# Moving the low-part weight split from VectorE to GpSimd in a hybrid decoder block

## The chip, the cores and the metric

The kernel runs on one core of one Trainium2 chip. The metric is the device time of one execution in microseconds; three runs of the kernel before gave 488.75, 488.77 and 489.01.

The engines are called as in the profile: PE is TensorE, PEld its weight loads, ACT is ScalarE, DVE is VectorE, POOL is GpSimd, SP issues the DMAs.

## The reference

One layer of a decoder block over 512 tokens of width 1024. A combined input projection of the normalised input feeds three head groups (a gated linear recurrence "RG-LRU" after a short convolution, an attention in three branches "NSA", a forgetting attention "FOX"); each is gated by its own path, and one output projection maps them back.

```python
def hybrid_layer(x, norm_g, w_in, w_out, ...):
    h = rmsnorm(x, norm_g)
    proj = jnp.einsum('bsd,de->bse', h, w_in)
    (lru_u, lru_z, nsa_q, nsa_kc, nsa_vc, nsa_ks, nsa_vs, nsa_kw, nsa_vw, nsa_gl, nsa_z,
     fox_q, fox_k, fox_v, fox_fl, fox_z) = jnp.split(proj, IN_OFFSETS, axis=-1)
    y_lru = rglru_group(lru_u, lru_z, ...)
    y_nsa = nsa_group(nsa_q, nsa_kc, nsa_vc, nsa_ks, nsa_vs, nsa_kw, nsa_vw, nsa_gl, nsa_z, ...)
    y_fox = fox_group(fox_q, fox_k, fox_v, fox_fl, fox_z, ...)
    y = jnp.concatenate([y_lru, y_nsa, y_fox], axis=-1)
    return x + jnp.einsum('bse,ed->bsd', y, w_out)
```

Queries and keys are RMS-normalised per head of 64 channels.

## The kernel before

**The projections.** Both projections are computed from float32 data split in two parts, high and low. The weights come as 51 chunks of 128 x 1024 (39 of the input projection, in the order of the list `CHUNKS`, and 12 of the output projection). Chunk `c` passes through three steps on three queues:

1. SP loads it into one of three `raw` buffers (`load_w`, which first waits for `wl_ready` of chunk `c-3`).
2. ACT copies it as the high part into one of four `wh` buffers (`split`, line 447), when the projection that used the buffer is done.
3. DVE subtracts the high part from the raw chunk, which gives the low part `wl` (`split_low`, line 713: one instruction of 128 x 1024 with both inputs in SBUF).

PE then does three matmuls for each of the eight slices of the contraction: high x high, low x high, high x low (`project`, lines 1058 to 1060). The input `x` is split likewise (`xh` on ACT, `xl` on DVE, line 929), and its squares, whose mean gives the norm, are taken by DVE (line 925) and, for three of eight slices, by POOL (line 423).

**The order.** Each engine's instructions are written out by hand as a loop over the chunks, and semaphores tie the engines together. In loop `c`, ACT first makes the seeds of the previous chunk's normalisation (`norm_seeds`, lines 455 to 458), then splits chunk `c+3`, squares the new projection (line 479), and rounds the previous chunk's normalised result (`norm_high`, line 523). DVE evacuates projection `c` from PSUM (`evac`, line 691), does the normalisation of chunk `c-1` (`after`, lines 730 to 737), then such parts of the recurrence and the compressed branch as are due, and as the last thing of the loop `split_low(c+3)`. PE computes the mean of squares of chunk `c-1` in the middle of projection `c` (`head_mean`, line 1069), so it needs ACT's square by then. Three PSUM banks take the projections in turn.

**The stages.** Recurrence projections `u` with convolution (line 702) and gates (lines 1077, 1078); keys, compressed keys and values and queries of NSA with the tails of the recurrence (`lru_tail`, lines 773 to 778); value projections with tokens on partitions, read from PSUM by ACT (line 537); four `zl` projections with the compressed attention between them (lines 828 to 852, 1104 to 1123); the NSA attention; the FOX queries, keys and values; four `zn` projections; the FOX attention; four `zf` projections (lines 864, 870, 1002, 1007); the output projection (lines 1282 to 1284) and the stores. In the two attentions there is no weight split.

**POOL** has little to do in the kernel before: memsets, three squares of `x`, and eight products of 128 x 512 for the recurrence (lines 429 and 434), in a loop over the chunk number that only orders them.

Of the kernel before, what the change touches and what calls it, by code (L numbers as in the profile page):

```python
# [18 lines left out]
F32 = mybir.dt.float32  # L19
# [3 lines left out]
ALU = mybir.AluOpType  # L23
# [5 lines left out]
KT = D // P  # L29
# [10 lines left out]
ET = D_MIX // P  # L40
# [8 lines left out]
N_IN = len(CHUNKS)  # L49
N_STREAM = N_IN + ET  # L50
# [5 lines left out]
RAW, HL = 3, 4  # L56
AHEAD = 3
# [33 lines left out]
def program(nc, xT, x_tok, w_in, w_out, chan, const, lru_w, cmp_w, out):  # L91
    ctx = ExitStack()
    with ctx:
# [3 lines left out]
        def sb(name, shape, dt=F32, where=ctx):  # L97
            return where.enter_context(nc.sbuf_tensor(name, shape, dt))


        raw = sb("raw", [P, RAW, D])
        wh = sb("wh", [P, HL, D], F32R)
        wl = sb("wl", [P, HL, D], F32R)
# [92 lines left out]
        wh_ready, wl_ready, w_used = sem("wh_ready"), sem("wl_ready"), sem("w_used")  # L196
# [212 lines left out]
        @block.gpsimd  # L409
        def _(pool):  # L410
            nc.gpsimd.memset(ones[:, :], 1.0).then_inc(ones_ready, 1)
            nc.gpsimd.memset(eps1[:, :], EPS)
            nc.gpsimd.memset(half_eps[:, 0:1], -0.5 * EPS)
            nc.gpsimd.memset(half_eps[:, 1:2], -32 * EPS)
            nc.gpsimd.memset(eps64[:, :], 64 * EPS)
            nc.gpsimd.memset(one1[:, :], 1.0)
            nc.gpsimd.memset(c_parts[:, :], 0.0)
            nc.gpsimd.memset(k_cmp[:, :, :], 0.0)
            nc.gpsimd.memset(v_cmp[:, :, :], 0.0)
            nc.gpsimd.memset(v_blocks[:, :, :], 0.0).then_inc(small_consts, 1)  # L420
            for k in POOL_SQUARES:
                pool.wait_ge(x_loaded[k], 16)
                nc.gpsimd.tensor_tensor(pool_square(k), x_raw[:, k, :], x_raw[:, k, :], ALU.mult).then_inc(x_sq_pool, 1)
            for c in range(N_STREAM):
                j = c - AHEAD - 1
                if 0 <= j < LRU_T:

                    pool.wait_ge(lru_sig, 2 * j + 2)
                    nc.gpsimd.tensor_tensor(ig[:, j, :], ig[:, j, :], xc[:, j, :], ALU.mult).then_inc(lru_ix, 1)
                j = c - AHEAD - 1 - LRU_T  # L430
                if 0 <= j < LRU_T:
                    pool.wait_ge(lru_sqrt, j + 1)
                    pool.wait_ge(lru_ix, j + 1)
                    nc.gpsimd.tensor_tensor(ig[:, j, :], ig[:, j, :], u_pad[:, j, 0:SEQ],
                                            ALU.mult).then_inc(lru_ixs, 1)
# [219 lines left out]
        def _(dve):  # L655
# [50 lines left out]
                        else:  # L706
                            ins.then_inc(conv_done, 1)

            def split_low(c):
                if c >= N_STREAM:  # L710
                    return
                dve.wait_ge(wh_ready, c + 1)
                dve.tensor_tensor(wl[:, c % HL, :], raw[:, c % RAW, :], wh[:, c % HL, :].bitcast(F32),  # L713
                                  ALU.subtract).then_inc(wl_ready, 1)

            def lru_output(j):

                dve.wait_ge(zl_sig, j + 1)
# [200 lines left out]
            for k in range(KT):  # L919
                dve.wait_ge(x_loaded[k], 16)  # L920
                if k in VECTOR_SQUARES:
                    i = VECTOR_SQUARES.index(k)
                    if i >= 2:
                        dve.wait_ge(x_sq_used, VECTOR_SQUARES[i - 2] + 1)
                    dve.tensor_tensor(qr[:, i % 2, :], x_raw[:, k, :], x_raw[:, k, :], ALU.mult).then_inc(x_sq, 1)
                if k == 0:
                    dve.wait_ge(chan_loaded, 16)
                dve.wait_ge(xh_ready, k + 1)
                dve.scalar_tensor_tensor(xl[:, k, :], x_raw[:, k, :], ch("norm_g", k), xh[:, k, :].bitcast(F32),
                                         ALU.mult, ALU.subtract).then_inc(xl_ready, 1)  # L930
                if k == KT // 2 + 1:
                    split_low(0)
            split_low(1)

            dve.wait_ge(const_loaded, 16)
            dve.tensor_copy(ident_b[:, :], ident)
# [14 lines left out]
            dve.wait_ge(std_ready, 1)  # L951
            dve.reciprocal(rstd_bc[:, :], rstd_bc[:, :]).then_inc(rstd_ready, 1)
            dve.wait_ge(rstd_ready, 1)
            split_low(2)
            for c in range(NSA_END):
                if CHUNKS[c][0] == "zl":
                    cmp_probs(CHUNKS[c][1])
                before(c)

                if c == AT["kc", 0]:  # L960
                    dve.wait_ge(rstd_T, 1)
                    dve.tensor_copy(rstd_col[:, :], AUX_B[:, :].rearrange("p (t c) -> p t c", t=NT)[:, :, 0])\
                       .then_inc(rcol_ready, 1)
                if c == AT["vc", 0]:
                    branch_gates()
                    log_sigmoid()
                if c == AT["ks", 0]:
                    pair_pe(0)
                if c == AT["nq", 0]:
                    cmp_out(0)  # L970
                    pair_pe(1)
                if c == AT["nq", 2]:
                    cmp_out(1)
                if c == AT["vn", 0]:
                    cmp_values()
                if c >= 1:
                    after(c - 1)
                for i, step in enumerate(TAIL_AT):
                    if step == c:
                        lru_tail(i // 2, i % 2)  # L980
                if c == AT["nq", 3]:
                    cmp_norm()
                if CHUNKS[c][0] == "zl":
                    cmp_transposed(CHUNKS[c][1])
                split_low(c + AHEAD)
            attention(0, NSA_UNITS)
            for c in range(NSA_END, FOX_END):
                before(c)
                after(c - 1)
                if c == FIRST_Z + 1:  # L990
                    forget_gates()
                if CHUNKS[c][0] == "zn" and c < FOX_END - 1:
                    z_times_o(c)
                split_low(c + AHEAD)
            attention(NSA_UNITS, UNITS)
            dve.wait_ge(s_ready, UNITS)
            for c in range(FOX_END, N_IN):
                i = c - FIRST_Z
                evac(c)
                z_times_o(c)  # L1000
                dve.wait_ge(yh_ready, split_outputs(LRU_T + i))
                dve.tensor_tensor(yl[:, LRU_T + i, :], qr[:, i % 2, :], yh[:, LRU_T + i, :].bitcast(F32),
                                  ALU.subtract).then_inc(yl_ready, 1)
                for e in older_outputs(i):
                    dst, src = output_tile(e)
                    dve.wait_ge(yh_ready, split_outputs(e))
                    dve.tensor_tensor(dst(yl), src, dst(yh).bitcast(F32), ALU.subtract).then_inc(yl_ready, 1)
                split_low(c + AHEAD)
            for e in range(ET):
                split_low(N_IN + e + AHEAD)  # L1010
            dve.wait_ge(res_loaded, 16)
            for n, t in enumerate(OUT_ORDER):
                for half in range(2):
# [352 lines left out]
```

## Time and profile before

| | us |
|---|---|
| median of 3 runs | 488.77 |
| the profiled execution | 488.75 |
| its span | 486.6 |
| outside the span | 2.15 |

The profile shows one execution. Its page gives the busy time of each engine, the busy share in 40 equal slices, the chain of work that ended last, and the costliest groups of instructions with the idle time before them. A timeline has one line for each instruction, or for several of one line in a row (x3: three). The first number is the start in microseconds from the span's start, the second the duration, and the bracket at the end tells how long the engine sat idle before and what released it.

### The profile page before, as it was taken

How to read it: one execution, taken by the hardware profiler on the slowest of the kernel's cores; microseconds unless marked ns; L12 is line 12 of the kernel's file. 1: busy time of each engine (PE TensorE's matmuls, PEld its weight loads, DVE VectorE, ACT ScalarE, POOL GpSimd, SP SyncE). 2: the span in 40 equal slices, each digit the busy share in tenths (PEclk: the TensorE clock that was granted, in tenths of full speed). 3: DMA queues.
4: the chain of work that ended last, by engine and by line, in shares of the span. 5: the costliest groups of instructions: out<-in, count | busy, mean ns of one | idle time of the engine just before them, and what ended most of it. 6: DMA issues, size and time to landing. Idle time of an engine off the chain costs nothing.

```text
span 486.6 us, 7134 instructions
## 1 busy us (share of the span) xinstructions
PE 466.6 (96%) x2632; PEld 383.0 (79%) x2632; DVE 320.7 (66%) x584; ACT 250.1 (51%) x472; POOL 16.8 (3%) x25
## 2 busy tenths in 40 slices
PE   5899999999779999999999999999999999899997
PEld 2576777778668799999987797888799987688885
DVE  4977479877977978878736873757966547722204
ACT  4656684767354765555517874851655535312200
POOL 3012230000000000000000000000000000000000
PEclk9999999999959999999999999999999999999999
DMA  7732234431121200000002224461300002742004
GB/s 253 289 95 79 92 83 131 119 96 50 71 97 43 88 0 2 1 2 2 0 1 88 80 71 153 109 195 44 129 2 2 1 1 86 288 144 86 1 0 172
DMA packets 12961, 39.55 MB, mean 81 GB/s; under 512 B 1792, under 2 KB 2048, under 8 KB 12672
## 3 DMA queue, kind: packets, MB, share of 16 engines
q1 hardware_dynamic: 12928, 39.11, 24.7%
q8 instruction: 21, 0.34, 0.3%
q14 instruction: 12, 0.10, 0.1%
HBM read 32.81 MB, written 2.10 MB: 72 GB/s over the span
## 4 chain that ended last, share of the span: by engine, by line
PE 81%; DVE 12%; ACT 3%; issue 2%; DMA 1%; POOL 0%; SPq 0%; DVEq 0%; ACTq 0%
PE bank L1058 10%; PE bank L1060 10%; PE bank L1059 10%; PE bank L1167 10%; PE bank L1153 6%; PE bank L1282 4%; PE bank L1284 4%; PE bank L1283 4%; PE bank L1141 4%; PE bank L1145 3%; DVE wl L713 2%; PE bank L1069 2%; PE bank L1195 2%; PE bank L1038 2%; PE bank L1040 2%
## 5 line engine op out<-in xcount | busy, mean ns | idle before, releaser
L1058 PE MATMUL bank<-xh,wh 128*128 128x512 f32 (+1 forms) x264 | 113.6, 430 | 0.0
L1060 PE MATMUL bank<-xh,wl 128*128 128x512 f32 (+1 forms) x264 | 105.2, 398 | 0.0
L1059 PE MATMUL bank<-xl,wh 128*128 128x512 f32 (+1 forms) x264 | 104.7, 396 | 0.0
L713 DVE TENSOR_TENSOR wl<-raw,wh 128x1024 fp32r<-128x1024 f32 x51 | 63.1, 1241 | 32.6 <-ACT wh L447 32.1
L447 ACT ACTIVATE wh<-raw 128x1024 fp32r<-128x1024 f32 x51 | 53.2, 1049 | 34.0 <-PE bank L1284 33.2
L555 ACT ACTIVATE probs<-bank,negmax 128x128 f32<-128x128 f32 (+1 forms) x96 | 50.2, 526 | 37.5 <-DVE negmax L905 30.6
L905 DVE TENSOR_REDUCE negmax<-bank 128x1 f32<-128x128 f32 (+1 forms) x96 | 45.7, 488 | 25.2 <-PE bank L1145 23.3
L1059 PEld LDWEIGHTS bank<-xl,wh 128*128 128x128 f32 (+1 forms) x264 | 49.7, 188 | 15.1 <-issue 3.9
L1058 PEld LDWEIGHTS bank<-xh,wh 128*128 128x128 f32 (+1 forms) x264 | 49.8, 189 | 15.0 <-issue 4.0
L1060 PEld LDWEIGHTS bank<-xh,wl 128*128 128x128 f32 (+1 forms) x264 | 49.6, 188 | 12.7
L1153 PE MATMUL bank<-cst,probs 128*128 128x128 f32 x240 | 42.5, 275 | 1.0 <-ACT probs L555 1.0
L1167 PE MATMUL bank<-v_nsa,pT 128*128 128x64 f32 x320 | 42.6, 264 | 0.0
L1167 PEld LDWEIGHTS bank<-v_nsa,pT 128*128 128x128 f32 x320 | 40.7, 191 | 1.2
L1282 PE MATMUL bank<-wh,yh 128*128 128x512 f32 x96 | 38.1, 397 | 2.4 <-DVE qr L691 2.4
L1283 PE MATMUL bank<-wl,yh 128*128 128x512 f32 x96 | 38.0, 396 | 0.0
L1284 PE MATMUL bank<-wh,yl 128*128 128x512 f32 x96 | 38.0, 396 | 0.0
L913 DVE COPY pT<-bank 128x128 f32<-128x128 f32 (+2 forms) x72 | 30.1, 418 | 1.7 <-PE bank L1153 1.5
L1153 PEld LDWEIGHTS bank<-cst,probs 128*128 128x128 f32 x240 | 28.6, 142 | 2.5 <-ACT probs L555 1.8
L1038 PE MATMUL bank<-wh,xh 128*128 128x256 f32 x96 | 28.4, 296 | 1.3 <-ACT v_nsa L537 1.3
L691 DVE TENSOR_TENSOR qr<-bank,rstd_bc 128x512 f32<-128x512 f32 (+1 forms) x23 | 15.8, 687 | 20.8 <-PE bank L1060 20.8
L1040 PE MATMUL bank<-wh,xl 128*128 128x256 f32 x96 | 26.9, 281 | 0.0
L1039 PE MATMUL bank<-wl,xh 128*128 128x256 f32 x96 | 26.9, 281 | 0.0
(198 smaller groups left out, 770.3 us busy)
## 6 DMA issues: line engine op xcount, KB each, us to landing
raw<-in_w_in SPq DMA_DIRECT2D x39, 512.0 KB, 3.4
raw<-in_w_out SPq DMA_DIRECT2D x12, 512.0 KB, 3.5
x_raw<-in_xT SPq DMA_DIRECT2D x8, 256.0 KB, 6.9
x_res<-in_x_tok SPq DMA_DIRECT2D x1, 2048.0 KB, 8.6
out_y<-y_out SPq DMA_DIRECT2D x8, 256.0 KB, 2.1
cmp_w_sb<-in_cmp_w SPq DMA_DIRECT2D x1, 1024.0 KB, 10.6
kh_fox<-kh_fox SPq DMA_DIRECT2D x8, 128.0 KB, 2.4
kl_fox<-kl_fox SPq DMA_DIRECT2D x8, 128.0 KB, 2.4
```

The costliest lines, as they stand in the source:

```text
L447: act.activation(wh[:, c % HL, :], raw[:, c % RAW, :], ACT.Copy).then_inc(wh_ready, 1)
L555: act.activation(probs[:, u % P_RING, 0:n], SCORE[u % S_RING][:, 0:n], ACT.Exp, bias=negmax[:, u % M_RING:u % M_RING + 1], accum_out=rsum[ ...
L713: dve.tensor_tensor(wl[:, c % HL, :], raw[:, c % RAW, :], wh[:, c % HL, :].bitcast(F32), ALU.subtract).then_inc(wl_ready, 1)
L905: dve.tensor_reduce(negmax[:, s % M_RING:s % M_RING + 1], SCORE[s % S_RING][:, 0:n], AX.X, ALU.max, negate=True).then_inc(max_ready, 1)
L1058: pe.matmul(dst, hi, xh[:, k, :], start=(k == 0), stop=False)
L1059: pe.matmul(dst, hi, xl[:, k, :], start=False, stop=False)
L1060: mm = pe.matmul(dst, lo, xh[:, k, :], start=False, stop=(k == KT - 1))
L1153: mm = pe.transpose(PT[u % PTB][:, cols], probs[:, u % P_RING, cols], ident)
L1167: mm = pe.matmul(OUT[v % 2][:, t * HD:(t + 1) * HD], pT[:, u % PT_RING, j * P:(j + 1) * P], val[:, j, :], start=(j == 0), stop=(j == t))
L1282: pe.matmul(dst, yh[:, e, toks], wh[:, c % HL, cols], start=(e == 0), stop=False)
L1283: pe.matmul(dst, yh[:, e, toks], wl[:, c % HL, cols], start=False, stop=False)
L1284: mm = pe.matmul(dst, yl[:, e, toks], wh[:, c % HL, cols], start=False, stop=(e == ET - 1))
```

## The change

The 51 subtractions that give `wl` leave DVE's program and go into POOL's. There each stands at the head of POOL's loop over the chunks, behind a wait for `wh_ready` of its chunk, and ahead of the recurrence products of that loop, which were POOL's only work there. The instruction, its operands and its semaphore are the same; the engine that runs it is another. On DVE the seven call sites and the helper are gone.

```diff
--- before.py
+++ after.py
@@ -422,6 +422,9 @@
                 pool.wait_ge(x_loaded[k], 16)
                 nc.gpsimd.tensor_tensor(pool_square(k), x_raw[:, k, :], x_raw[:, k, :], ALU.mult).then_inc(x_sq_pool, 1)
             for c in range(N_STREAM):
+                pool.wait_ge(wh_ready, c + 1)
+                nc.gpsimd.tensor_tensor(wl[:, c % HL, :], raw[:, c % RAW, :], wh[:, c % HL, :].bitcast(F32),
+                                        ALU.subtract).then_inc(wl_ready, 1)
                 j = c - AHEAD - 1
                 if 0 <= j < LRU_T:
 
@@ -706,13 +709,6 @@
                         else:
                             ins.then_inc(conv_done, 1)
 
-            def split_low(c):
-                if c >= N_STREAM:
-                    return
-                dve.wait_ge(wh_ready, c + 1)
-                dve.tensor_tensor(wl[:, c % HL, :], raw[:, c % RAW, :], wh[:, c % HL, :].bitcast(F32),
-                                  ALU.subtract).then_inc(wl_ready, 1)
-
             def lru_output(j):
 
                 dve.wait_ge(zl_sig, j + 1)
@@ -928,9 +924,6 @@
                 dve.wait_ge(xh_ready, k + 1)
                 dve.scalar_tensor_tensor(xl[:, k, :], x_raw[:, k, :], ch("norm_g", k), xh[:, k, :].bitcast(F32),
                                          ALU.mult, ALU.subtract).then_inc(xl_ready, 1)
-                if k == KT // 2 + 1:
-                    split_low(0)
-            split_low(1)
 
             dve.wait_ge(const_loaded, 16)
             dve.tensor_copy(ident_b[:, :], ident)
@@ -951,7 +944,6 @@
             dve.wait_ge(std_ready, 1)
             dve.reciprocal(rstd_bc[:, :], rstd_bc[:, :]).then_inc(rstd_ready, 1)
             dve.wait_ge(rstd_ready, 1)
-            split_low(2)
             for c in range(NSA_END):
                 if CHUNKS[c][0] == "zl":
                     cmp_probs(CHUNKS[c][1])
@@ -982,7 +974,6 @@
                     cmp_norm()
                 if CHUNKS[c][0] == "zl":
                     cmp_transposed(CHUNKS[c][1])
-                split_low(c + AHEAD)
             attention(0, NSA_UNITS)
             for c in range(NSA_END, FOX_END):
                 before(c)
@@ -991,7 +982,6 @@
                     forget_gates()
                 if CHUNKS[c][0] == "zn" and c < FOX_END - 1:
                     z_times_o(c)
-                split_low(c + AHEAD)
             attention(NSA_UNITS, UNITS)
             dve.wait_ge(s_ready, UNITS)
             for c in range(FOX_END, N_IN):
@@ -1005,9 +995,6 @@
                     dst, src = output_tile(e)
                     dve.wait_ge(yh_ready, split_outputs(e))
                     dve.tensor_tensor(dst(yl), src, dst(yh).bitcast(F32), ALU.subtract).then_inc(yl_ready, 1)
-                split_low(c + AHEAD)
-            for e in range(ET):
-                split_low(N_IN + e + AHEAD)
             dve.wait_ge(res_loaded, 16)
             for n, t in enumerate(OUT_ORDER):
                 for half in range(2):
```

## Rows read from the trace of the kernel before

**Rows 1.** Page, parts 1 and 2: busy us and share; granted clock in tenths, by slice.

```profile
PE 466.6 (96%) x2632; PEld 383.0 (79%) x2632; DVE 320.7 (66%) x584; ACT 250.1 (51%) x472; POOL 16.8 (3%) x25
...
PEclk9999999999959999999999999999999999999999
```

**Rows 2.** Page, part 5: a cost group; busy us, mean ns, idle before, releaser.

```profile
L713 DVE TENSOR_TENSOR wl<-raw,wh 128x1024 fp32r<-128x1024 f32 x51 | 63.1, 1241 | 32.6 <-ACT wh L447 32.1
```

**Rows 3.** Who waited for whom: total us, times, longest.

```profile
PE bank L1113 <- DVE qr L843: 4.7, 1, 4.7
...
PE bank L1282 <- DVE qr L691: 2.4, 1, 2.4
...
PE bank L1038 <- ACT v_nsa L537: 1.3, 1, 1.3
```

**Rows 4.** Five-microsecond stretches: busy us (instructions) by engine, granted clock, DMA.

```profile
135.00:140.00 5.00, 3.30 (x13) 3.12 (x14) 4.49 (x11) 4.23 (x5) 0.00 (x0) 0.50 0.19 64
...
140.00:145.00 5.00, 5.00 (x14) 3.86 (x14) 4.18 (x11) 2.65 (x3) 0.00 (x0) 0.54 0.32 104
...
345.00:350.00 5.00, 4.33 (x35) 3.42 (x34) 4.81 (x11) 4.41 (x12) 0.00 (x0) 1.00 0.63 207
```

**Rows 5.** GpSimd instructions of line 434: duration ns min/median/max, first and last start.

```profile
L434 POOL TENSOR_TENSOR ig<-ig,u_pad x4: 1085/1194/2284, 59.3 to 63.9; 128x512 f32<-128x512 f32 x4
```

**Rows 6.** Timeline of POOL: start us, us, instruction, idle before.

```profile
39.87 1.30 POOL L429 TENSOR_TENSOR ig<-ig,xc 128x512 f32<-128x512 f32 x1 [3.68 <-ACT ig L490]
```

**Rows 7.** Timeline of DVE: without and with POOL beside it.

```profile
31.57 2.32 DVE L702 SCALAR_TENSOR_TENSOR xc<-u_pad,chn,xc 128x512 f32<-128x512 f32 x3 [0.89 <-ACT xc L467]
...
38.38 3.34 DVE L702 SCALAR_TENSOR_TENSOR xc<-u_pad,chn,xc 128x512 f32<-128x512 f32 x3 [0.88 <-ACT xc L467]
...
59.37 2.32 DVE L713 TENSOR_TENSOR wl<-raw,wh 128x1024 fp32r<-128x1024 f32 x1
```

**Rows 8.** Timeline of DVE, the start.

```profile
11.69 2.38 DVE L929 SCALAR_TENSOR_TENSOR xl<-x_raw,chn,xh 128x512 fp32r<-128x512 f32 x2
...
16.39 0.68 DVE L925 TENSOR_TENSOR qr<-x_raw 128x512 f32<-128x512 f32 x1
```

**Rows 9.** Timeline of ACT, the start.

```profile
14.75 1.06 ACT L447 ACTIVATE wh<-raw 128x1024 fp32r<-128x1024 f32 x1 [0.30 <-DMA raw<-in_w_in]
```

**Rows 10.** Timeline of PE, the gates of the third LRU tile.

```profile
43.92 1.02 PE L1077 MATMUL bank<-xc,lru_w_sb 128*128 128x512 f32 x2
```

**Rows 11.** Groups by line, DVE alone, 64 to 133 us.

```profile
L713 DVE TENSOR_TENSOR wl<-raw,wh 128x1024 fp32r<-128x1024 f32 x9 | 10.8, 1214 | 0.1
```

**Rows 12.** Timeline of DVE, two evacuations that waited.

```profile
87.78 0.69 DVE L691 TENSOR_TENSOR qr<-bank,rstd_bc 128x512 f32<-128x512 f32 x1 [1.21 <-PE bank L1060]
...
104.90 0.69 DVE L691 TENSOR_TENSOR qr<-bank,rstd_bc 128x512 f32<-128x512 f32 x1 [0.90 <-PE bank L1060]
```

**Rows 13.** Timeline of DVE, one key/query normalisation.

```profile
265.46 0.68 DVE L730 TENSOR_TENSOR work<-work,bank 128x512 f32<-128x512 f32 x1
...
266.17 0.69 DVE L731 SCALAR_TENSOR_TENSOR std<-work,std 128x512 f32<-128x512 f32 x1
...
266.90 0.75 DVE L732 SCALAR_TENSOR_TENSOR qr<-qr,chn,std 128x512 f32<-128x512 f32 x1
```

**Rows 14.** Timeline of ACT, the same normalisation and the next.

```profile
265.24 1.05 ACT L447 ACTIVATE wh<-raw 128x1024 fp32r<-128x1024 f32 x1
...
267.68 1.28 ACT L523 ACTIVATE q_fox<-qr 64x512 fp32r<-64x512 f32 x2 [0.87 <-DVE qr L732]
...
269.21 0.69 ACT L455 ACTIVATE std<-bank,eps 128x512 f32<-128x512 f32 x1 [0.24 <-PE bank L1069]
...
271.70 1.05 ACT L447 ACTIVATE wh<-raw 128x1024 fp32r<-128x1024 f32 x1
```

**Rows 15.** Timeline of ACT, reads of the next token-major projection.

```profile
285.35 0.82 ACT L537 ACTIVATE v_fox<-bank,rstd_col 128x256 f32<-128x256 f32 x2
...
287.20 0.47 ACT L537 ACTIVATE v_fox<-bank,rstd_col 128x256 f32<-128x256 f32 x1 [1.03 <-PE bank L1040]
```

## The prediction

> **What bounds the kernel now.** I read the page first. PE is busy for 466.6 of 486.6 us and its clock is full in all but one slice [rows 1]: the kernel is bound by TensorE, and DVE, at 66%, matters only where PE waits for it. The step that moves is 51 instructions of 1.24 us, 63.1 us of DVE time [rows 2], and most of that is hidden. The list of waits shows where it isn't: 4.7 us at line 1113, where the compressed attention of the first tile is late, 2.4 us at line 1282 ahead of the output projection, 1.3 us behind ACT's read of the NSA values [rows 3]; a stretch ahead of the FOX attention lacks 0.67 us of PE [rows 4]. The table of stretches adds a second cost at the 4.7 us wait: after it PE runs at a granted clock of 0.50 and 0.54 [rows 4], the lower level of 1.2 GHz. At half clock 3.3 us of work lost about 1.65 us, and in the next stretch 0.46 x 5.0 = 2.3 us were lost, 3.9 in all; as the first of these instructions also wait for DVE's copies I count 3.4.
>
> So a change that only freed DVE could win about ten microseconds. The question is what the same subtraction costs on POOL, and what it does to DVE from there.
>
> **What one subtraction costs on POOL.** No row shows 128 x 1024 there. At 128 x 512 with two SBUF inputs POOL took 1.08 us back to back [rows 5] and 1.30 us alone [rows 6]. Twice these is 2.2 to 2.6 us; I take 2.4 (1.30 for the first half, 1.08 for the second). The Trainium skill ("GPSIMD Engine Reference", Performance versus the Vector engine) has 4497 ns for 2048 columns; an estimate from that page is 2.25 us. POOL has time for this: projections follow each other at 5.6 us and more, and the low part is made about three chunks ahead. No matmul should wait for `wl` itself.
>
> **What it does to DVE.** Three chained convolution instructions take 2.32 us when POOL is idle and 3.34 when POOL's product of 39.87 falls among them; a subtraction that takes 1.2 us elsewhere takes 2.32 at 59.37, where four POOL products start [rows 5 to 7]. So a DVE instruction with two SBUF inputs stands still for 1.0 to 1.1 us beside a POOL instruction of 1.1 to 1.3. One of double length should hold it up for 1.0 + 1.08 = 2.1 us. Ends of this price: 0, if POOL's longer instruction gave way in the middle, and 2.4, its whole length. I take 2.1, since the three meetings on DVE in these rows all cost nearly the whole instruction. The Trainium skill ("SBUF — State Buffer", Who interferes with whom) calls it an exclusive lock for the whole instruction, and also says that a DVE instruction with at most one SBUF input passes freely. The first half agrees with the 1.0 us above; no row has a DVE instruction with a PSUM input beside POOL. In my sum evacuations (line 691) and line 730 pass freely; blocked too, they would add at most a few tenths, as POOL's requests mostly fall elsewhere.
>
> The price is thus: DVE loses a 1.2 us instruction and gains a 2.1 us standstill, at a moment that ACT sets, for POOL starts when `wh` is ready. Now by stages.
>
> *Start.* PE's first projection waits for the squares of slices 6 and 7; the last ends at 16.39 + 0.68 = 17.07 [rows 8]. Of the two early `wl` only the first stands ahead of it (-1.2). POOL is ready with the first at 12.7 (end of its last square) and with the second at 15.81 [rows 9], so both meet DVE's chain of two-input squares and `xl`: +4.2. Sum +3.0. If neither met it: -1.2.
>
> *Recurrence.* The third convolution ends at 38.38 + 3.34 = 41.72 [rows 7], its gates start on PE at 43.92 [rows 10]: 2.2 us of cover for a block of 2.1. I take 0 (bound: 2 if the cover of one tile is short).
>
> *64 to 133 us.* Here DVE is nearly without a gap and PE's waits of 4.7 and 1.3 us depend on it. Nine `wl` leave, 1.21 us each [rows 11]; two of them were followed by a wait anyway, so 7 x 1.21 = 8.5 us count. Nine come on POOL: 9 x 2.1 = 18.9, less 0.8 for one that falls partly beside an evacuation. Three of POOL's own products (line 434, now queued behind the `wl` of chunks 9 to 11 and so moved from an idle time of DVE into its tails) add 3 x 1.0. The idle times of 1.21 and 0.90 absorb 2.1 [rows 12]. So the first compressed tile is late by 18.1 + 3.0 - 8.5 - 2.1 = 10.5 us. But PE's stall ahead of the NSA values then grows from 1.3 to 5 or more. The clock falls there, in a time that DVE bounds, and has risen again by line 1113: the 3.4 us are saved. Sum +7.1.
>
> *zl projections.* A DVE loop is as long as PE's, 7.8 us. The `wl` leaves (1.2), POOL's comes among two-input ratios and scalings, where a 1.2 us part of its 2.1 shows: 0.
>
> *FOX queries and first key.* This is the part with no DVE shortage. A loop of dependencies runs seeds (ACT), lines 730 to 732 (DVE, 2.2 us), line 523 (ACT, 1.3), the next seeds (2.5): 271.70 - 269.21 = 2.5 and 6.0 in all, under PE's 6.46 a chunk (271.70 - 265.24) [rows 13, 14]. The split stands right behind the seeds; its end, 1.05 us later, calls POOL while line 731 runs, and line 732 then stands still for 2.1. The loop becomes 8.1: over three periods of 6.46 and one of 6.2 it loses 3 x 1.64 + 1.9 = 6.8 us. ACT's reads of the values come behind it; PE needs the first of them only when its third tile is done, 1.4 us later (287.20 against 285.35 + 0.4) [rows 15]. Sum +5.4.
>
> *FOX keys 1 to 3.* Two such periods: 1.6 + 1.9 - 1.4 = +2.1.
>
> *zn and zf projections.* The gap of 0.67 [rows 4] goes: -0.6. In zf, three loops each drop 1.2 us and take about 1.0 (2.1, less an evacuation and a wait for ACT): -0.7 of the 2.4 [rows 3].
>
> *Attentions and output projection.* No split in the first; in the second PE takes 5.6 us a chunk against 2.4 on POOL: 0. SP's loads wait for `wl` of three chunks before and come later by at most 1.2 us with one chunk's time to spare.
>
> Sum: 3.0 + 0 + 7.1 + 0 + 5.4 + 2.1 - 0.6 - 0.7 = +16.3. The profiled execution took 488.75 us, 2.15 us outside its span, 0.02 from the median: 505.1, so 505.
>
> **The rivals.**
>
> *No contention that counts (478).* The DVE side is simply relieved: -1.2 at the start, -3.4 at line 1113 (1.2 for chunk 15, 2.3 for chunks 16 and 17, less 0.1) and -3.4 for the clock, -0.7 and -1.7 at the two later gaps: -10.4, 478.4. Against it stand three meetings in which DVE was held up. Chance 0.12.
>
> *POOL gives way (492).* DVE holds its place when its instructions are back to back, and POOL runs mostly in the 0.7 to 0.9 us in which DVE waits for ACT; half of the blocks disappear. Halfway between the two sums: (-10.4 + 16.3) / 2 = +3, 492. For it speaks POOL's longest instruction, 2284 ns against 1085, which waited for DVE [rows 5]. Chance 0.18.
>
> *The contention is dearer (515).* The pause of PE between the squares of slices 5 and 6 grows from 2 us to almost 5, like the one that cost the clock before: +3.4; the clock at line 1113 isn't saved: +3.4; POOL takes 2.6 rather than 2.4, on some 17 blocks: +3.4. Together 515.3. It decides from a pause of about 4.7 us on [rows 3]. Chance 0.22.
>
> **How the numbers follow.** The forecast has 0.48, with its own range of 499 to 512. The three others have 0.12, 0.18 and 0.22. Range for eight in ten: 490 to 518, which leaves out the first rival and the far end of the last. Under 0.2%, about 1 us, this kernel's time can't be told from no change. Faster: 0.12, and the low edge of "gives way" 0.02, so 0.14. Same: 0.04. Slower: 0.82.
>
> **What would show it.** Right: POOL's instructions of 2.2 to 2.6 us; line 732 at 2.8 us instead of 0.75 in nearly every normalisation; the mean of squares (line 1069) late in FOX; the first projection 3 us later; PE's wait for the NSA values at 5 us or more. DVE's busy time would fall by less than half of the 63 us. Wrong: line 732 at 0.75 with POOL beside it, or PE waiting for `wl` itself, which would make POOL's own length the cause and not the port; or a line 1113 that comes earlier than at 136.7 us.

## The result: 4.7% slower

| | us | runs |
|---|---|---|
| kernel before | 488.89 (488.75 to 489.80) | 4 |
| kernel after | 512.53 (511.00 to 513.17) | 4 |

The ratio is 1.0474, its 95% interval 1.0455 to 1.0494. The forecast was 505 in a range of 490 to 518. The profiled executions have spans of 486.6 and 511.8 us: 25.2 us to explain, of which the forecast had 16.3.

Lines move with the diff: 713 is now 426 (on POOL), 732 is 728, 843 is 839, 1113 is 1100, 1069 is 1056, 1282 is 1269, 925 is 921, 1195 is 1182.

The page of the kernel after, its parts 1 and 2 (busy us and share; granted clock in tenths, 40 slices), 4 (the chain) and 5 (cost groups):

```profile
PE 474.5 (93%) x2632; PEld 387.1 (76%) x2632; DVE 315.1 (62%) x533; ACT 250.0 (49%) x472; POOL 144.3 (28%) x76
...
PEclk9799998999796999999999999999999999999999
...
PE 62%; DVE 25%; ACT 7%; issue 4%; DMA 1%; SPq 0%; ACTq 0%; DVEq 0%
...
L426 POOL TENSOR_TENSOR wl<-raw,wh 128x1024 fp32r<-128x1024 f32 x51 | 128.8, 2530 | 323.3 <-ACT wh L450 323.3
...
L728 DVE SCALAR_TENSOR_TENSOR qr<-qr,chn,std 128x512 f32<-128x512 f32 x14 | 32.5, 2321 | 0.5
```

Read these against [rows 1, 2]. DVE gave away 51 instructions of 63.1 us and is busy for only 5.6 us less: 57.5 us have gone into longer instructions. The largest part, 22 us, is in line 728: it took 0.75 us [rows 13] and now takes 2.32 on average (11 of the 14 take 2.73 to 2.77, three still 0.75). Nobody had given it more work. DVE's part of the chain that ended last is 25%, against 12% before. The clock, which dipped in one slice, is now low at the start and around 125 to 160 us, with a smaller dip in the slice that ends at 90 us.

The list of waits of the kernel after (total us, times, longest), to be held against [rows 3]:

```profile
PE bank L1182 <- DVE qr L921: 11.1, 5, 4.7
PE bank L1056 <- ACT sq L482: 8.2, 6, 2.6
PE bank L1100 <- DVE qr L839: 7.1, 3, 6.1
PE bank L1025 <- ACT v_fox L540: 2.3, 2, 1.2
PE bank L1025 <- ACT v_nsa L540: 1.7, 1, 1.7
...
PE bank L1269 <- DVE qr L694: 1.1, 1, 1.1
...
PE bank L1064 <- DVE xc L705: 0.5, 1, 0.5
```

The wait for the squares stands in the list of the kernel before too, so 4.6 us of the 11.1 are new:

```profile
PE bank L1195 <- DVE qr L925: 6.5, 2, 4.5
```

PE waits for nothing that POOL makes: no line names `wl`. It waits for DVE, and in line 1056 (the mean of squares, a new entry) for an ACT that DVE kept waiting. To place the loss, the same instruction of both traces is compared, here DVE's evacuation of a projection (start before, start after):

| up to | before | after | shift | shift forecast |
|---|---|---|---|---|
| last square of `x` | 16.39 | 19.30 | +2.9 | +3.0 |
| end of the recurrence projections | 51.38 | 57.39 | +6.0 | +3.0 |
| first compressed tile starts (line 828, now 824) | 132.65 | 147.96 | +15.3 | +13.5 |
| last `zl` projection | 163.93 | 181.97 | +18.0 | +10.1 |
| FOX, last key but two | 295.71 | 319.69 | +24.0 | +15.5 |
| first `zn` projection | 326.49 | 353.09 | +26.6 | +17.6 |
| last `zn` projection | 344.55 | 371.14 | +26.6 | +17.0 |
| last `zf` projection | 414.84 | 440.09 | +25.3 | +16.3 |

### The profile page after: what moved, and what is told of

The parts are those of the page before. It is cut to its first block, busy times and chain, and to the rows that moved or that the text cites. A ratio compares the mean times of both kernels' runs of the same rounds, so it can differ in the third digit from the quotient of the medians.

```text
span 511.8 us, 7133 instructions
## 1 busy us (share of the span) xinstructions
PE 474.5 (93%) x2632; PEld 387.1 (76%) x2632; DVE 315.1 (62%) x533; ACT 250.0 (49%) x472; POOL 144.3 (28%) x76
## 4 chain that ended last, share of the span: by engine, by line
PE 62%; DVE 25%; ACT 7%; issue 4%; DMA 1%; SPq 0%; ACTq 0%; DVEq 0%
PE bank L1154 9%; PE bank L1045 7%; PE bank L1046 7%; PE bank L1047 7%; PE bank L1140 5%; DVE qr L728 5%; PE bank L1269 4%; PE bank L1271 4%; PE bank L1270 4%; PE bank L1128 4%; PE bank L1132 3%; DVE std L727 2%; DVE kv_pe L786 2%; DVE work L726 2%; PE bank L1129 1%
## 5 line engine op out<-in xcount | busy, mean ns | idle before, releaser
L426 POOL TENSOR_TENSOR wl<-raw,wh 128x1024 fp32r<-128x1024 f32 x51 | 128.8, 2530 | 323.3 <-ACT wh L450 323.3
L1045 PE MATMUL bank<-xh,wh 128*128 128x512 f32 (+1 forms) x264 | 114.9, 435 | 0.0
L1045 PEld LDWEIGHTS bank<-xh,wh 128*128 128x128 f32 (+1 forms) x264 | 50.5, 191 | 15.5 <-issue 4.1
L1003 DVE TENSOR_TENSOR y_out<-bank,x_res 128x512 f32<-128x512 f32 x8 | 5.5, 691 | 57.3 <-PE bank L1271 57.3
L1025 PE MATMUL bank<-wh,xh 128*128 128x256 f32 x96 | 30.2, 314 | 4.1 <-ACT v_fox L540 2.3
L728 DVE SCALAR_TENSOR_TENSOR qr<-qr,chn,std 128x512 f32<-128x512 f32 x14 | 32.5, 2321 | 0.5
## 6 DMA issues: line engine op xcount, KB each, us to landing
cmp_w_sb<-in_cmp_w SPq DMA_DIRECT2D x1, 1024.0 KB, 10.7
```

The source lines that it names most:

```text
L426: nc.gpsimd.tensor_tensor(wl[:, c % HL, :], raw[:, c % RAW, :], wh[:, c % HL, :].bitcast(F32), ALU.subtract).then_inc(wl_ready, 1)
L728: dve.scalar_tensor_tensor(qr[:, n % 2, :], qr[:, n % 2, :], ch(GAIN[kind]), std[:, :], ALU.mult, ALU.mult).then_inc(normed, 1)
L1045: pe.matmul(dst, hi, xh[:, k, :], start=(k == 0), stop=False)
```

## What the timelines show

**The pattern.** Timeline of the kernel after, DVE and then POOL, one FOX query normalisation (start us, duration, instruction, idle before):

```profile
285.16 0.69 DVE L726 TENSOR_TENSOR work<-work,bank 128x512 f32<-128x512 f32 x1 [1.06 <-ACT bank L461]
285.88 0.69 DVE L727 SCALAR_TENSOR_TENSOR std<-work,std 128x512 f32<-128x512 f32 x1
286.61 2.74 DVE L728 SCALAR_TENSOR_TENSOR qr<-qr,chn,std 128x512 f32<-128x512 f32 x1
...
286.18 2.62 POOL L426 TENSOR_TENSOR wl<-raw,wh 128x1024 fp32r<-128x1024 f32 x1 [5.51 <-ACT wh L450]
```

POOL starts at 286.18, while line 727 runs, and ends at 288.80. Line 728 begins at 286.61 and ends at 289.35, 0.55 us after POOL. Line 727 reads two SBUF tiles as well, but had begun before POOL and takes its usual 0.69 us: here the one that starts second is held. This is the 2.1 us standstill of the forecast, nearly to the tenth (2.74 - 0.75 = 2.0). All eight FOX normalisations show 2.74 to 2.77.

**The start.** DVE, then PE, kernel after:

```profile
11.74 4.29 DVE L925 SCALAR_TENSOR_TENSOR xl<-x_raw,chn,xh 128x512 fp32r<-128x512 f32 x2
15.95 0.68 DVE L921 TENSOR_TENSOR qr<-x_raw 128x512 f32<-128x512 f32 x1
16.55 2.83 DVE L925 SCALAR_TENSOR_TENSOR xl<-x_raw,chn,xh 128x512 fp32r<-128x512 f32 x1
19.30 0.68 DVE L921 TENSOR_TENSOR qr<-x_raw 128x512 f32<-128x512 f32 x1
...
16.68 1.12 PE L1182 MATMUL bank<-qr,ones 128*128 128x512 f32 x2 [2.79 <-DVE qr L921]
20.04 2.08 PE L1182 MATMUL bank<-qr,ones 128*128 128x512 f32 x2 [2.23 <-DVE qr L921]
```

Two low parts of `x` stand still beside POOL's first two instructions (12.68 and 16.01). The last square is 2.9 us late, as forecast. But PE now pauses twice, 2.79 and 2.23 us with 1.12 us of work between, and its clock goes down. Stretches of 5 us of the kernel after (busy us of PE, PEld, DVE, ACT, POOL, each with its instructions; granted clock, DMA share, GB/s):

```profile
15.00:20.00 5.00, 1.12 (x2) 0.30 (x2) 5.00 (x5) 2.22 (x2) 3.29 (x2) 0.83 0.58 212
20.00:25.00 5.00, 4.96 (x10) 3.25 (x11) 4.39 (x11) 2.58 (x3) 1.14 (x1) 0.50 0.60 205
...
150.00:155.00 5.00, 0.93 (x5) 0.93 (x6) 4.27 (x7) 2.95 (x4) 2.34 (x1) 0.64 0.08 13
155.00:160.00 5.00, 5.00 (x16) 4.25 (x16) 3.71 (x9) 3.17 (x5) 0.18 (x1) 0.50 0.26 95
160.00:165.00 5.00, 5.00 (x19) 3.96 (x19) 3.27 (x6) 1.05 (x1) 2.50 (x1) 0.83 0.30 87
```

In the kernel before, PE was granted 1.00 in both of the first two stretches. The shift grows from 2.9 to 6.0 by the third projection and stays there through the recurrence. PE's timeline divides these 3.1 us. The last matmul of the second projection starts at 34.35 us instead of 29.06, so at +5.3: 2.4 us are the slower clock. The rest, 0.7 us, is no clock: the third instruction of the first convolution (line 705) takes 2.77 us instead of 0.75 beside POOL's instruction of 31.82 to 34.62, and PE's gates wait 0.5 us for it (line 1064), starting at 35.22 instead of 29.29. One execution of each kernel was profiled, and the clock of the start also varies without the change: in two runs below (chunks 38 and later on POOL, and the last one), whose start is that of the kernel before, PE paused for 2.0 us ahead of the last squares and was granted 0.66 from 15 to 20 us. The last three rows are the compressed tile: the lower level of 1.2 GHz comes behind the pause there too, just as in [rows 4].

**The compressed tile.** Kernel after, DVE, then POOL:

```profile
151.50 2.52 DVE L839 TENSOR_TENSOR qr<-qr,cmp_stat 128x256 f32<-128x256 f32 x1
...
160.30 0.42 DVE L835 TENSOR_REDUCE cmp_stat<-qr 128x8 f32<-128x256 f32 x1
160.76 1.78 DVE L836 TENSOR_SCALAR cmp_stat<-cmp_stat 128x8 f32<-128x8 f32 x1
...
151.40 2.34 POOL L426 TENSOR_TENSOR wl<-raw,wh 128x1024 fp32r<-128x1024 f32 x1 [5.89 <-ACT wh L450]
159.82 2.68 POOL L426 TENSOR_TENSOR wl<-raw,wh 128x1024 fp32r<-128x1024 f32 x1 [6.08 <-ACT wh L450]
```

Two things that the forecast did not have. The low part of chunk 18 comes exactly at the last instruction ahead of PE's wait (line 839, 2.52 us for work of 0.42). And line 836, which has a single input in SBUF and takes 0.17 us alone, ends at 162.54, together with POOL's instruction at 162.50. So an instruction with one SBUF input can be held too. The reduce of line 835, also with one input, runs beside the same POOL instruction in its usual 0.42. The Trainium skill ("SBUF — State Buffer", Who interferes with whom) draws the line in the same place: `copy`, `cast` and `tensor_scalar` can contend for the shared port where a 2-port mode applies, while `tensor_reduce` does not on trn2. These rows agree for the two kinds; that such a mode was in use here, no row shows.

## The experiments

Ratios are against the kernel before, with their 95% intervals. A "shift" is again the start of the same DVE instruction against the kernel before.

### POOL writes the buffer without reading

```diff
-nc.gpsimd.tensor_tensor(wl[:, c % HL, :], raw[:, c % RAW, :], wh[:, c % HL, :].bitcast(F32),
-                        ALU.subtract).then_inc(wl_ready, 1)
+nc.gpsimd.memset(wl[:, c % HL, :].bitcast(F32), 0.0).then_inc(wl_ready, 1)
```

> The kernel after, with each of POOL's 51 subtractions replaced by one memset of the same 128 x 1024 tile to zero, with the same wait and semaphore (the low part of the weights is left out). A memset writes SBUF and reads nothing. Theory (DVE stands still while a POOL instruction that reads SBUF runs): nothing is left but DVE's relief, 478 us (475 to 482), line 728 at 0.75 us everywhere. Rival (the loss comes from POOL's place in the order: waits on wh, products queued behind, wl later): most of the loss stays, 500 us or more.

Measured: 477.94 us (477.45 to 479.56), ratio 0.9765 (0.9738 to 0.9791). From the page, and from the timelines of DVE and POOL in a query normalisation:

```profile
PE 464.3 (97%) x2632; PEld 381.4 (80%) x2632; DVE 264.2 (55%) x533; ACT 250.1 (52%) x472; POOL 63.5 (13%) x76
...
260.10 0.75 DVE L727 SCALAR_TENSOR_TENSOR qr<-qr,chn,std 128x512 f32<-128x512 f32 x1
...
259.56 0.96 POOL L426 MEMSET wl<- 128x1024 f32 x1 [5.50 <-ACT wh L449]
```

The run leaves the low part of the weights out. The order of the work, the semaphores and DVE's program are those of the kernel after; POOL's reads are gone, and with them some 1.5 us of each instruction's length. The scaling keeps its 0.75 us beside the memset, DVE's busy time is 56 us below that of the before kernel, and the time falls to the 478 of the rival without contention. So POOL's place in the order, its waits for `wh_ready` and the missing DVE instructions cost nothing; the whole loss of the change, and 11 us of gain besides, hang on POOL's subtraction itself. As the memset is also shorter (0.96 against 2.4 us), this run alone doesn't tell reading from length. That a writer of any length would be harmless wasn't tried.

### The reading alone, with DVE's work left in place

```diff
 # kernel before; POOL, for chunks 0 to 17
+pool.wait_ge(wh_ready, c + 1)
+if c:
+    pool.wait_ge(ballast_done, c)
+nc.gpsimd.tensor_tensor(o_nsa[:, 0:2, :].rearrange("p t c -> p (t c)"), raw[:, c % RAW, :],
+                        wh[:, c % HL, :].bitcast(F32), ALU.subtract).then_inc(ballast_done, 1)
 ...
```

Not shown: SP's loads and ACT's splits also wait for `ballast_done` before they write the buffers that POOL still reads, and DVE before it first writes `o_nsa`.

> The kernel before, DVE's subtractions in place, and for chunks 0 to 17 POOL does the same subtraction once more into a tile that is not used until later. DVE does no less and wl comes as early as before; only what POOL's reading does to DVE is added. Theory: start +4.2 and the clock +3.1, 64 to 133 us 9 x 2.1 + 3.0 - 0.8 - 2.1 = +19: 515 us (508 to 520). Rival (POOL's order or a late wl is to blame): 489.

Measured: 510.97 us (510.52 to 513.63), ratio 1.0454 (1.0419 to 1.0489); 4 us below the expectation. Shifts: +9.1 behind the recurrence (on the sixth projection; +10.7 on the fifth, where the row of the table above is read), +25.6 at the first `zl` projection, +25.3 from the second one to the end, in an execution that was the slowest of the four. A result that nobody reads, made on an idle engine, costs 22 us of a TensorE-bound kernel. The list of waits of PE says how:

```profile
PE bank L1209 <- DVE qr L939: 11.0, 3, 6.1
PE bank L1127 <- DVE qr L855: 6.8, 1, 6.8
...
PE bank L1052 <- DVE wl L725: 2.7, 1, 2.7
PE bank L1091 <- DVE xc L714: 2.4, 1, 2.4
```

The first two are the start and the compressed tile, as in the kernel after; the last is the first convolution. The third was not expected: here PE does wait for `wl`. DVE makes it in this run, in its usual 1.22 us (start 129.98), but behind a queue that the holds have made late. So "`wl` comes as early as before" did not hold, and this run alone can't exclude a late `wl` as a part of the loss; in the kernel after, no matmul waited for one. Without the relief of the moved instruction eighteen chunks cost as much as the 51 did with it.

### Shorter instructions on POOL

```diff
+for part in range(4):
+    cols = slice(part * 256, (part + 1) * 256)
+    ins = nc.gpsimd.tensor_tensor(wl[:, c % HL, cols], raw[:, c % RAW, cols],
+                                  wh[:, c % HL, cols].bitcast(F32), ALU.subtract)
+ins.then_inc(wl_ready, 1)
```

> The kernel after, each POOL subtraction in four instructions of 128 x 256. Theory (the hold lasts one POOL instruction): a hold is 0.5 to 0.6 us instead of 2.1, line 728 at 1.3 us instead of 2.7, the FOX loop at 6.6 us instead of 8.1 which gives back about 8 us, start and NSA some 6 more: 498 us (492 to 504). Rival (what counts is POOL's total reading time): 512 us or, with four times the overhead, more.

Measured: 489.84 us (489.20 to 493.31, 10 runs), ratio 1.0023 (1.0004 to 1.0042). The direction was right, the size far off and below the range: nearly the whole loss of 23.6 us goes, not 14.5 us of it. Page, and timelines of DVE and POOL:

```profile
L428 POOL TENSOR_TENSOR wl<-raw,wh 128x256 fp32r<-128x256 f32 x204 | 172.7, 879 | 260.4 <-ACT wh L453 260.4
...
L731 DVE SCALAR_TENSOR_TENSOR qr<-qr,chn,std 128x512 f32<-128x512 f32 x14 | 15.5, 1107 | 0.5
...
263.95 1.11 DVE L731 SCALAR_TENSOR_TENSOR qr<-qr,chn,std 128x512 f32<-128x512 f32 x1
...
263.43 4.07 POOL L428 TENSOR_TENSOR wl<-raw,wh 128x256 fp32r<-128x256 f32 x4 [11.14 <-ACT wh L453]
```

The same scaling is now held for 0.36 us (1.11 - 0.75) instead of 2.0, and POOL is the one that is stretched: four quarters take 4.07 us here where one whole instruction took 2.62. Each engine gets in between the other's instructions, and POOL has the time. The dependency loop of the FOX normalisations, lengthened by 0.4 us or so, fits again under PE's 6.46 a chunk: the shift doesn't grow through FOX (+3.5 at both ends). What is left is +2.0 at the start and +2.0 up to the first `zl`, of which 0.5 is gone by the last; -2.0 comes back in `zf`. The expectation priced each hold at half; a loop with slack doesn't pay in proportion. The run also answers what the memset left open: POOL is busier here than in the kernel after (172.7 against 128.8 us), it still reads both operands, and a low part takes it longer; so neither POOL's own time nor a late `wl` was the loss, but the unbroken hold on DVE.

### The start: which of POOL's early instructions cost what

Three runs keep the kernel after and change its beginning. First, the subtractions of chunks 0 to 2 stay on DVE, where they were:

```diff
+def ON_POOL(c):
+    return c >= 3        # 6 in the second run
 ...
```

> The kernel after, but chunks 0, 1 and 2 stay on DVE where they were; POOL takes over from chunk 3. Theory: the first projection is as early as before (+0 instead of +2.9) and PE's clock does not fall in the start (3.1 us): 506.5 us (505 to 508). Rival (the start has slack and what is won is waited for later): 511 to 513.

Measured: 509.86 us (508.93 to 510.81), ratio 1.042 (1.0392 to 1.0449): only 2.7 us come back, where 6 were expected. The start itself is cured (shift +0.7 at the last square). But POOL's first two instructions now run back to back, beside the first convolution (DVE, then POOL):

```profile
27.32 5.20 DVE L714 SCALAR_TENSOR_TENSOR xc<-u_pad,chn,xc 128x512 f32<-128x512 f32 x3 [0.89 <-ACT xc L479]
...
25.98 5.20 POOL L435 TENSOR_TENSOR wl<-raw,wh 128x1024 fp32r<-128x1024 f32 x2 [12.49 <-DVE wl L727]
```

Three chained instructions of 2.32 us in all [rows 7] take 5.20, PE's gates wait 2.4 us, and the shift is +3.4 at the end of the recurrence. The second run goes further, with chunks 0 to 5 on DVE:

> The kernel after, but chunks 0 to 5 stay on DVE (the run before kept only 0 to 2). Theory: what the run before did not get back is POOL's splits of chunks 3 and 4 falling on the first convolution (5.20 us for three instructions, PE waits 2.4 for it); with these on DVE too the start is the one of the kernel before and all 6.0 us come back: 506.5 us (505.5 to 508). Rival (PE is then held up later in the recurrence stage instead): 509 to 511.

Measured: 508.53 us (507.27 to 508.64), ratio 1.0386 (1.0367 to 1.0405), 0.5 above the range expected. The shift at the end of the recurrence is +0.85 instead of 6.0, so 5.1 us of the start's loss is undone in the profiled executions (the medians differ by 4.0); at the first `zl` it is +12.2 and at the end +20.1. The last square is 0.8 us early, PE pauses once for 1.98 us as before, and the convolutions are free. The clock fell all the same: PE was granted 0.66 from 15 to 20 us, and the shift goes from -0.8 to +0.85. So the late square, the second pause and the held convolution belong to the first low parts; of the clock only that the fall is longer with them (0.83 and 0.50 in two stretches).

In the third run POOL's second instruction is kept away from the squares:

```diff
 pool.wait_ge(wh_ready, c + 1)
+if c == 1:
+    pool.wait_ge(x_sq, len(VECTOR_SQUARES))
```

> The kernel after, but POOL's split of chunk 1 waits until all of DVE's squares are done, so one hold and not two falls before them. Theory: the last square is 0.9 us late instead of 2.9 and the pause of PE stays too short for its clock to fall, but the convolution then meets the splits of chunks 3 and 4: the recurrence stage ends 3.4 to 4.3 us late instead of 6.0, 510.3 us (509.5 to 511.5). Rival (one hold is enough to drop the clock): 512 to 513.

Measured: 515.15 us (514.64 to 516.24), ratio 1.0532 (1.0514 to 1.0550): slower than the kernel after, where 2 us less were expected. DVE behind the squares, then POOL:

```profile
17.84 2.33 DVE L934 TENSOR_TENSOR work<-cst 96x8 f32<-96x8 f32 x1
20.21 0.16 DVE L936 TENSOR_TENSOR work<-work,cst 96x8 f32<-96x8 f32 x1
20.41 0.69 DVE L937 CAST head_sel_f<-work 96x1024 bf16<-96x1024 f32 x1
21.02 2.36 DVE L941 TENSOR_SCALAR csp<-chn 128x4 f32<-128x4 f32 x1
23.42 2.31 DVE L942 TENSOR_TENSOR csp<-csp 128x4 f32<-128x4 f32 x1
...
17.14 3.02 POOL L428 TENSOR_TENSOR wl<-raw,wh 128x1024 fp32r<-128x1024 f32 x1 [2.57 <-DVE qr L923]
20.87 4.85 POOL L428 TENSOR_TENSOR wl<-raw,wh 128x1024 fp32r<-128x1024 f32 x2 [0.71 <-ACT wh L452]
```

The last square is on time, and the block has moved to DVE's preparation of constants, whose held instructions have 4 or 8 columns. Line 936 shows what such an instruction costs alone, 0.16 us; beside POOL they take 2.3. They stand ahead of the reciprocal that the first evacuation needs, which so starts at 29.24 us, as late as in the kernel after (29.25). The convolution behind it is held as well, 2.71 us for 0.75, and PE now waits 4.5 us for it; behind that wait its clock is granted 0.50 from 35 to 40 us, and the shift goes from +5.0 on the second projection to +8.4 on the third. The expectation that the clock would not fall behind the squares missed too: it was granted 0.66 from 15 to 20 us, behind a pause of 2.79. A hold is priced by POOL's instruction, not by the one that it meets.

### FOX: the hold moved from line 728 to line 733

```diff
 pool.wait_ge(wh_ready, c + 1)
+if c - AHEAD - 1 in NORMED and c - AHEAD > NSA_END:
+    pool.wait_ge(normed, nth_normed(c - AHEAD - 1) + 1)
```

> The kernel after, but in the FOX projections POOL also waits for `normed`, so its reading starts when line 728 is done and meets line 733 instead, which is not in the loop of seeds. Theory (the FOX loss is the hold on line 728 inside that loop): 5.95 + 2.6 us come back, 504 us (503 to 506), with line 728 at 0.75 there. Rival (wherever POOL reads, DVE loses 2.1 us and PE feels it): 511 to 513.

Measured: 503.37 us (502.13 to 503.89), ratio 1.0293 (1.0272 to 1.0314). Timeline of DVE, then POOL, the second FOX query:

```profile
282.25 0.75 DVE L730 SCALAR_TENSOR_TENSOR qr<-qr,chn,std 128x512 f32<-128x512 f32 x1
283.70 2.38 DVE L735 TENSOR_TENSOR q_fox<-qr,q_fox 64x512 fp32r<-64x512 f32 x1 [0.70 <-ACT q_fox L528]
...
283.15 2.38 POOL L428 TENSOR_TENSOR wl<-raw,wh 128x1024 fp32r<-128x1024 f32 x1 [4.30 <-DVE qr L730]
```

POOL's instruction is the same and still holds DVE; but it now meets line 735 (733 in the kernel after), behind the hand-over to ACT. The shift through FOX goes from +15.1 to +15.1, where the kernel after has +18.0 to +26.6. One wait takes away the 8.6 us of FOX, which shows that the loop of seeds, lines 726 to 728 and 526 (ACT's rounding) was what lost them. The span is 11.5 us shorter than that of the kernel after: these 8.6, and 2.9 that it had gained before FOX, 2.0 of them at a quicker start of this profiled execution (+4.0 instead of +6.0). The medians differ by 9.2, so the quicker start is no part of what the wait is worth.

### Where the gain was: `zf` alone, and an order of its own

The kernel before, with POOL's subtraction only for the chunks from 38 on, one `zf` and the output projection:

```diff
+def ON_POOL(c):
+    return c >= FOX_END + AHEAD
```

> The kernel before, with only chunks 38 to 50 (the splits made in the zf projections and the output projection) on POOL, one instruction each. Theory: the four loops of zf keep what they won in the kernel after, 1.35 us, and nothing else moves: 487.5 us (486.9 to 488.2). Rival (in zf too a hold costs as much as the instruction that left): 489 to 491.

Measured: 486.46 us (486.01 to 487.21, 6 runs), ratio 0.9953 (0.9937 to 0.9969), 0.4 below the range expected. PE's wait ahead of the output projection is 1.1 us instead of 2.4 [rows 3], and between the first and the last `zf` the shift goes from -0.8 to -2.2: -1.35, the very figure that the table above gives for the kernel after. The other 0.8 us of this execution is made where the program is unchanged: +0.6 at the start, where the clock was granted 0.66 from 15 to 20 us, and -1.3 at the compressed tile, where it was low for a shorter time (1.00, 0.55 and 0.77 from 130 to 145 us, against 0.94, 0.50 and 0.54). Whether that is luck of the execution or a small shift of timing stays open.

The rest of the gain that prediction and first run located, at the compressed tile, needs no POOL. In this kernel (before, everything on DVE) the low parts of chunks 16 to 21 come later, out of the stretch in which DVE has no gap:

```diff
+if s in (20, 24):                       # in the NSA attention
+    split_low(NSA_END + s // 4 - 4)
 ...
-split_low(c + AHEAD)
+if c < AT["vn", 0]:
+    split_low(c + AHEAD)
+elif c >= AT["zl", 0]:
+    split_low(c + AHEAD - 2)
```

> The kernel before, all on DVE; the subtractions of chunks 16 and 17 no longer stand ahead of the first compressed tile but each of chunks 16 to 19 two loops later, and 20 and 21 inside the NSA attention. Theory (the wait of 4.7 us at the first compressed tile is DVE's queue, and its length is what drops PE's clock): 2.3 us from the queue and 3.4 from the clock, 483 us (482 to 485). Rival (the wl are then late for their own projections, or raw loads hold ACT): 487 to 491.

Measured: 487.51 us (483.91 to 489.36, 12 runs), ratio 0.9969 (0.9949 to 0.9990): a gain, but a fourth of the one expected, and a time that only the rival's range (487 to 491) holds. The rival's cause isn't seen: no matmul waits for `wl`. The wait at the compressed tile is halved, from 4.7 to 2.5 us, the clock behind it is low for a shorter time (granted 0.66 from 135 to 140 us, 1.00 after that), and the last `zf` is 3.6 us earlier; but then PE's clock drops once more, ahead of the output projection, where PE has waited 2.4 us (mean clock of the runs 0.986 to 1.0; the one run at 1.0 is the one of 483.91). Window of that place:

```profile
410.00:415.00 5.00, 2.88 (x7) 2.33 (x8) 3.50 (x6) 1.74 (x4) 0.00 (x0) 0.72 0.57 203
```

Both changes to the kernel before together, POOL now in quarters, which also shortens that wait:

> The kernel of the run before this one (deferred subtractions), and chunks 38 to 50 on POOL in quarters of 128 x 256. Theory: the two gains add: 483 - 2.0 = 481 us (480 to 483.5). Rival (the zf gain needs the late DVE of the kernel before): 483.

Measured: 482.82 us (481.20 to 485.00, 6 runs), ratio 0.9876 (0.9851 to 0.9902). It beats both kernels, the one before by 1.2%. Its waits:

```profile
PE bank L1135 <- DVE qr L860: 2.4, 1, 2.4
...
PE bank L1304 <- DVE qr L706: 0.4, 1, 0.4
```

Compressed tile 2.4 instead of 4.7 us, output projection 0.4 instead of 2.4. Most of this kernel's low parts (38 of 51) are still made by DVE.

## Why the prediction was right, and which terms were off

The mechanism was the one forecast: a DVE instruction gains a standstill of POOL's length where DVE loses an instruction of 1.2 us. The sum was 7.5 us short: 512.5 lies 0.5 above that case's own range (499 to 512) and nearer to the dearer rival's 515, though inside the range for eight in ten. Step by step:

- *POOL's instruction.* 2.4 us was forecast from two rows of half its size; alone it takes 2.38 to 2.42, and 2.53 on average. Right.
- *The hold on DVE.* Forecast 2.1, measured 2.0 in FOX. Right; the memset run and the quarters together show that the hold, and nothing else in the change, is the loss.
- *Start, +3.0.* The squares came 2.9 late. **The clock that falls behind them was missed**: another 2.4. It stood in the text, but as a part of the "dearer" rival, at 3.4. Its condition, a pause of about 4.7 us, isn't how it came: two pauses, of 2.8 and 2.2, and in other runs a single one of 2.0 was followed by a low clock too.
- *Recurrence, 0.* Measured +0.7, all in the first tile: its convolution, held for 2.0, makes PE's gates wait. The row that gave 2.2 us of cover was of the third tile; from there it was enough (+6.0 on the third and on the sixth projection). With two POOL instructions in a row the first tile costs 2.4 us of PE's time.
- *Up to the first compressed tile, +10.5.* Measured +9.3, 1.2 less. One sign did not come: PE's wait for the NSA values was to be 5 us or more and is 1.7, behind one of 2.6 for the mean of squares.
- *The clock at line 1113, -3.4.* **The step that failed by most.** The reasoning was that the clock would fall earlier and be up again by then. It did fall earlier (0.75 at 125 to 130 us, 0.78 at 135 to 140), but PE paused again, 6.1 us at line 1100, and the clock fell again. From 150 to 165 us it was granted 0.64, 0.50 and 0.83, in the kernel before 0.94, 0.50 and 0.54 from 130 to 145: 5.1 us of full clock are missing in either. Nothing was saved.
- *Between line 828 and the wait.* **A missing term**: chunk 18's low part lands on line 839, +2.1. The count "nine come on POOL" had ended one chunk too early.
- *`zl` projections, 0.* +0.6 by the shifts. One cause seen is line 836: three of its four instructions were held, against the claim that one SBUF input passes freely. The prediction had taken the claim over without its condition (see the compressed tile above). For evacuations and line 730 (one of two inputs in PSUM) the claim held: line 726 took 0.67 us at 99.73, beside a POOL instruction of 99.05 to 102.05.
- *FOX, +5.4 and +2.1.* Measured +6.0 and +2.6; the loop of dependencies was right, as the run that moved the hold shows.
- *`zn`, -0.6.* Measured 0.0.
- *`zf`, -0.7.* Measured -1.35, and the same with POOL in `zf` alone. The split leaves DVE, and the hold costs less than was counted.

The misses add up: 2.4 + 0.7 - 0.1 up to the recurrence's end; -1.2 + 3.4 + 2.1 + 0.6 up to the attention; 0.6 + 0.5 in FOX; +0.6 and -0.65 behind it: 8.95, against 25.2 - 16.3 = 8.9. Three small misses, -0.1, -1.2 and -0.65, hid 2 us of the others.

The rivals. *No contention* (478) is the memset run, 477.9: its sum was right and its premise wrong. Its terms came only in part (in that execution about 2 us from the clock at the compressed tile, not 3.4, and 2.0 in `zf`), so the closeness of the number is partly luck. *POOL gives way* falls with line 728 in the kernel after, and turns out true for another kernel: with quarters POOL does give way, between instructions. *Dearer* (515) had two of its three terms come true, both on the clock (2.4 and 3.4 us where it had 3.4 each); the third, longer blocks, did not: a hold in FOX is 2.0 us. What stood in its place was the block at line 839, which no case had counted.

## What to carry to other kernels

An idle GpSimd isn't free capacity. Before moving an elementwise instruction there, ask which DVE instructions will stand beside it, and price each meeting at up to the whole GpSimd instruction, however small the DVE instruction is; then look for the loops in which that lies on the path (here seeds, scaling, rounding, next seeds). If the work has to go to GpSimd, cut it into short instructions (2.0 us of hold became 0.36 with four of 256 columns) and start it behind DVE's hand-over to the next engine, not ahead of it; in a kernel bound by TensorE, count a fall of the clock behind each new pause as a cost of its own (2.4 us at the start here).

## What the runs showed that wasn't expected

- A DVE instruction with one SBUF input can be held: `tensor_scalar`, 1.78 us instead of 0.17 on 128x8, and 2.36 on 128x4.
- The hold doesn't depend on the size of the DVE instruction: an instruction of 96x8 took 2.33 us, its neighbour of the same shape 0.16.
- The clock of the start differs between executions of the same program part: granted 1.00 from 15 to 20 us in the kernel before, 0.66 in two runs with the same start, each behind a pause of 2.0 us. A single profile can't price such a fall to the tenth.
- Quarters leave a hold of 0.36 us on each scaling (1.10 or 1.11 us, all 14) and about 0.5 on the last squares (1.21 instead of 0.68), and they make POOL pay: its mean is 879 ns for 256 columns in the kernel with 204 of them and 767 with 52 of them, beside 2.38 to 2.42 us for 1024 alone.
- In this kernel saved time tends to come back as a fall of the clock: the 3.6 us gained in the run with the deferred low parts were partly lost again behind a PE wait of 2.4 us that had been there before, without a fall.
